# Two weight pieces of expert 0 in side places, the row fetch beside weight transfers, and decay products in 32-row groups

## The chip, the cores and the metric

The kernel runs on one core of one Trainium2 chip. The metric is the device time of one execution in microseconds, on that core. Everything is float32.

## The reference, cut to what matters

One layer of a step over 512 sample tokens and 128 prompt tokens, width 1024. First a trunk (normalisation with modulation, an input projection, gated linear attention beside spatial gating, an output projection), then a mixture of 16 experts in which each expert chooses its tokens:

```python
# trunk, the part that gives the decays (two directions, low rank 16)
p = h @ w_in
la_f = log_sigmoid(p[..., OFF_AF:OFF_AF + 16] @ wa2_f + ba_f) / 16
la_b = log_sigmoid(p[..., OFF_AB:OFF_AB + 16] @ wa2_b + ba_b) / 16
...
# experts: 64 sample rows and 16 prompt rows each
probs = softmax(xf @ router_w)
gates, idx = top_k(probs.T, cap)
xe = xf[idx]                                   # the row fetch
h = silu(xe @ w1) * (xe @ w3)                  # 1024 -> 2048, per expert
ye = (h @ w2) * gates
out = zeros.at[idx].add(ye)
```

The weights of one expert (w1, w3, w2) are 25.2 MB, so the 16 experts read 403 MB. What is called "decay pre-activation" here is the argument of the two `log_sigmoid`; it is called z in the kernel.

## The kernel before, in words

Each engine has its own program, written out by hand in its order; semaphores join them. Nothing is planned at run time. TensorE's results go to eight accumulator banks; a table of job names (`JOB`) gives each result its bank and its turn in that bank, and `wait_bank_free` makes TensorE wait until the bank's former result has been read (`stored`).

**The decay products (L940 to L961 on TensorE, L1784 to L1800 on VectorE).** `w_a` holds the 32 low-rank columns of the input projection, and `a_up` the two 16-row matrices of the second product, repeated in four groups of 32 rows. Job `aS` is the sample's first product: for each of the eight 128-row steps kt of the contraction one product of 128x32 weights with 512 columns, the group kt mod 4 of the result's 128 rows being used in turn, so that the rows hold four partial sums. `aP` is the same for the 128 prompt columns. VectorE copies both to `aT`; TensorE waits for both, and then the second product adds the four partial sums by itself, since `a_up` repeats its rows: four jobs `zS` (one for each head, 512 columns, 128 rows of contraction) and one job `zP` (the four heads of the prompt, 128 columns each). VectorE adds the bias of each head and leaves z in memory, for all 640 tokens. ScalarE then begins the logarithms (L1464), VectorE a run of row sums of the modulation weights (`sum_ada`, L1713), and TensorE the projections v and g (L843). The job before `zP` in its bank is `qkP` (the prompt's q and k), which ScalarE reads with 16 small instructions at L1457.

**The weights.** A ring of six places of 2 MB each holds weights (`chunk(slot)`). Places 0 to 2 belong to the trunk's projections until they have been read; places 3 to 5 hold q, k, v and other trunk data. An expert has 12 pieces m of 2 MB: w1 and w3 in turn for m = 0 to 7, w2 for 8 to 11. All are loaded by the DMA queue of SyncE (SP), in program order: an entry that waits holds all behind it. Piece m goes to place `EXPERT_SLOT[m % 6]`, and waits until the piece before it in that place has been read. For expert 0 (L623 to L633): m = 0, 1, 2 after the last attention output was read; m = 3 after the last modulation weights; m = 4 after the first half of the prompt's output projection (job `out`, ST, 0), but also after `gathered`, the arrival of expert 0's sample rows; m = 5 after the second half of it. From there on, m waits for piece m - 6.

**The end of the trunk.** Rows x (tiles of 128 tokens) and their normalised form xn2 (in `feat`) are saved to DRAM by the queue of GpSimd (POOL), tile after tile (`save_rows`: `acc_saved` for x, `xn2_saved` for xn2). The top-64 search on VectorE ends with the row numbers of the sample; POOL then fetches the 64 rows of 4 KB of expert 0 from DRAM (L730). Meanwhile TensorE does the prompt's output projection (L1117) and a few products that fill in (L1098). It then transposes the rows (L1236), and the experts begin (L1273 for w1 and w3, L1289 and L1300 for w2). In expert 0, the first five pieces are used twice: first for the sample rows, then for the prompt rows, which are known later; a piece's place is free after the second use. Rows of the later experts are fetched in three parts by L701 while the experts run, and each expert's result is added to DRAM (L749). From expert 1 on the experts run in loops, the last one outside.

Of the kernel before, what the change touches and what calls it, by code (L numbers as in the profile page):

```python
# [17 lines left out]
ALU = mybir.AluOpType  # L18
# [6 lines left out]
P = 128  # L25
D = 1024
KT = D // P
# [164 lines left out]
EXPERT_SLOT = [3, 4, 5, 2, 0, 1]  # L192
LOADS_BEFORE = [CHUNK_SLOT.count(s) for s in range(RING)]
EXPERT_LOADS = 12

def trunk_kernel(nc, x_prompt, x_sample, s0_f, s0_b, c, c_ctx, ada_w, ada_b, norm1_w, w_in, wa2_f, ba_f,
                 wa2_b, ba_b, gla_norm_w, sgu_norm_w, sgu_ws, sgu_bs, w_out, norm2_w, router_w, w1, w3, w2,
                 final_norm_w, table, pos_row, pos_col, y_prompt, y_sample, new_f, new_b):
    with ExitStack() as ctx:
        def sb(name, cols):  # L200
            return ctx.enter_context(nc.sbuf_tensor(name, [P, cols], F32))

        def sem(name):
            return ctx.enter_context(nc.semaphore(name))
# [21 lines left out]
        fold = sb("fold", P)[:]  # L226
        x = sb("x", TILES * D)[:].rearrange("p (t d) -> p t d", t=TILES)
        feat = sb("feat", TILES * D)
# [30 lines left out]
        a_up = both[:, 7680:8192].rearrange("p (h n) -> p h n", h=HEADS)  # L259
        aT = both[:, 8192:8832]  # L260
        w_a = both[:, 8832:9088].rearrange("p (k n) -> p k n", k=KT)
# [86 lines left out]
        psum_stored = [sem(f"psum_stored{b}") for b in range(BANKS)]  # L348
        slot_loaded = [sem(f"slot_loaded{s}") for s in range(RING)]
        extra_loaded = {name: sem(f"extra_loaded_{name}") for name in EXTRA}  # L350
        qk_pair_loaded = [sem(f"qk_pair_loaded{c}") for c in range(PAIRS - 1)]
# [119 lines left out]
        def wait_stored(eng, n):  # L471
            eng.wait_ge(psum_stored[n % BANKS], n // BANKS + 1)
# [30 lines left out]
        def chunk(slot):  # L503
            return ring[:, slot * CHUNK_F:(slot + 1) * CHUNK_F]
# [8 lines left out]

        def wait_expert_chunk(pe, m, expert):
            slot = EXPERT_SLOT[m % RING]
            pe.wait_ge(slot_loaded[slot], 16 * (LOADS_BEFORE[slot] + m // RING + 1) + expert * (16 * EXPERT_LOADS // RING))
            return chunk(slot)
# [48 lines left out]
        def _(sp):  # L566
# [7 lines left out]
            for c, (piece, loaded) in enumerate(first_pieces):  # L574
# [12 lines left out]
            def load_expert_chunk(m, expert):  # L587
                slot = EXPERT_SLOT[m % RING]
                if m < 8:
                    which, k2 = EXPERT_CHUNKS[m]  # L590
                    src = (w1, w3)[which][0, bass.ds(expert, 1)].rearrange("a (p k) n -> p (a k) n", p=P)[:, 2 * k2:2 * k2 + 2, :]
                    dst = chunk(slot).rearrange("p (k n) -> p k n", k=2)
                else:
                    src = w2[0, bass.ds(expert, 1)].rearrange("a (p k) n -> p (a k) n", p=P)[:, (m - 8) * 4:(m - 8) * 4 + 4, :]
                    dst = chunk(slot).rearrange("p (k n) -> p k n", k=4)
                sp.dma_start(dst, src).then_inc(slot_loaded[slot], 16)

# [25 lines left out]
            sp.wait_ge(o_ready, TILES)  # L623
            for m in range(RING):
                if m >= 3:
                    wait_trunk_chunk_read(sp, chunk_before(EXPERT_SLOT[m], len(TRUNK_CHUNKS)))
                if m == 4:
                    sp.wait_ge(gathered, 16)
                load_expert_chunk(m, 0)
            for m in range(RING, EXPERT_LOADS):  # L630
                wait_expert_chunk_read(sp, m - RING, 0)
                load_expert_chunk(m, 0)
            with sp.Fori(1, LAST) as expert:  # L633
                for m in range(EXPERT_LOADS):
                    wait_expert_chunk_read(sp, m - RING, expert)
                    load_expert_chunk(m, expert)
# [20 lines left out]
        def _(pool):  # L657
# [116 lines left out]
        def _(pe):  # L774
# [177 lines left out]
            for hd in range(HEADS):  # L952
                n = JOB["zS", hd]
                wait_bank_free(pe, n)
                filled(nc.tensor.matmul(bank(n), a_up[:, hd, :], aT[:, 0:SAMPLE], start=True, stop=True), n)
            n = JOB["zP",]
            wait_bank_free(pe, n)
            for hd in range(HEADS):
                mm = nc.tensor.matmul(bank(n)[:, hd * P:(hd + 1) * P], a_up[:, hd, :], aT[:, SAMPLE:TOK], start=True, stop=True)
            filled(mm, n)  # L960
# [304 lines left out]
            def expert_products(expert, first=False, last=False):  # L1265
# [13 lines left out]
                def up_chunk(which, k2):  # L1279
                    return wait_expert_chunk(pe, EXPERT_CHUNKS.index((which, k2)), expert).rearrange("p (k n) -> p k n", k=2)  # L1280

# [22 lines left out]
                def down_chunk(i):  # L1304
                    return wait_expert_chunk(pe, 8 + i, expert).rearrange("p (k n) -> p k n", k=4)

# [347 lines left out]
        def _(dve):  # L1654
# [128 lines left out]

            for name, lo, hi in (("aS", 0, SAMPLE), ("aP", SAMPLE, TOK)):  # L1784
                n = JOB[name,]
                wait_filled(dve, n)
                stored(nc.vector.tensor_copy(aT[:, lo:hi], bank(n)[:, 0:hi - lo]), n)
# [6 lines left out]
            n = JOB["zP",]  # L1794
            wait_filled(dve, n)
            for hd in range(HEADS):
                ins = nc.vector.tensor_scalar(z3[:, hd, SAMPLE:TOK], bank(n)[:, hd * P:(hd + 1) * P],
                                              vecs[:, V_BA + hd:V_BA + hd + 1], None, ALU.add)
            stored(ins, n)
            nc.vector.memset(ones, 1.0).then_inc(ones_ready, 1)  # L1800
# [486 lines left out]
```

## Time and profile before

| | us |
|---|---|
| median of 3 runs | 1336.98 (1335.88 to 1337.0) |
| the profiled execution | 1337.34 |
| its span, first to last instruction | 1335.5 |
| TensorE busy | 1319.6 (99%) |
| VectorE busy | 462.4 (35%) |
| ScalarE busy | 170.5 (13%) |
| GpSimd busy | 109.4 (8%) |

The profile is of one execution; times in it are counted from its first instruction. TensorE (PE) is shown with its weight loads apart (PEld). A full float32 product shows as two records, so the count of records is twice that of the products in the code. Records overlap, as products are pipelined: how long a group takes is best read from its start to the next group's start. The granted clock is a share of full speed (1.00 is 2.4 GHz, 0.50 is 1.2 GHz). The DMA share is the mean busy share of the 16 DMA engines; it can pass 1 a little in short stretches. "To landing" counts from a transfer's issue to its arrival.

### The profile page before, as it was taken

To read this page: it belongs to the slowest core of one execution; us is meant where nothing else is said; L and a number is where in the kernel's file an instruction comes from. 1 tells how busy PE (TensorE), PEld (TensorE's weight loads), DVE (VectorE), ACT (ScalarE), POOL (GpSimd) and SP (SyncE) were. 2 spreads that over 40 slices of the span, in tenths; PEclk is the share of its full clock that TensorE was granted. 3 is DMA by queue.
4 is the path that set the end of the run, shared out by engine and by line. 5 is a ranking of instruction groups with operands and counts; after the bars stand their busy time and mean duration, and the time that the engine had idled before them with its cause. 6 is when DMAs were issued, how large, how long until landed. Compare 5 with 4: busy or idle time off the path is not lost.

```text
span 1335.5 us, 24267 instructions
## 1 busy us (share of the span) xinstructions
PE 1319.6 (99%) x10761; PEld 469.9 (35%) x10761; DVE 462.4 (35%) x850; ACT 170.5 (13%) x277; POOL 109.4 (8%) x119
## 2 busy tenths in 40 slices
PE   8999999999999999999999999999999999999997
PEld 3544555554333333333333333333333333333332
DVE  3189886977130403122121214041221212130405
ACT  3443624123100000000000000000000000000002
POOL 0300000110110101010000001010101000000000
PEclk8999999999999999999999999999999999999999
DMA  9733731247799999999999999999999999999996
GB/s 315 254 126 134 252 118 34 78 159 287 285 425 419 424 420 414 431 415 431 415 427 419 427 420 426 420 423 422 415 430 416 428 418 427 420 425 421 427 408 248
DMA packets 64350, 470.88 MB, mean 353 GB/s; under 512 B 5686, under 2 KB 17795, under 8 KB 39739
## 3 DMA queue, kind: packets, MB, share of 16 engines
q1 hardware_dynamic: 57184, 451.56, 81.6%
q0 software_dynamic: 6320, 18.45, 4.5%
q8 instruction: 26, 0.43, 0.1%
q10 hardware_dynamic: 810, 0.37, 0.1%
q14 instruction: 10, 0.07, 0.0%
HBM read 456.99 MB, written 13.37 MB: 352 GB/s over the span
## 4 chain that ended last, share of the span: by engine, by line
PE 94%; DMA 2%; DVE 1%; SPq 1%; issue 1%; ACT 0%; POOLq 0%; POOL 0%; DVEq 0%
PE psum L1273 48%; PE psum L1289 16%; PE psum L1300 8%; PE psum L843 8%; PE psum L1117 4%; PE psum L885 2%; PE psum L1059 2%; DMA ring<-in_exp_w_dram 2%; PE psum L930 1%; PE psum L1069 1%; SPq L578 1%; DMA ring<-in_ada_w_dram 1%; PE psum L786 0%; PE psum L1023 0%; PE psum L1028 0%
## 5 line engine op out<-in xcount | busy, mean ns | idle before, releaser
L1273 PE MATMUL psum<-ring,both 128*32 128x512 f32 x6144 | 664.6, 593 | 0.6 <-issue 0.6
L1273 PEld LDWEIGHTS psum<-ring,both 128*32 128x32 f32 x6144 | 199.4, 110 | 457.5 <-issue 457.3
L2206 DVE TENSOR_TENSOR both<-both,psum 128x512 f32<-128x512 f32 x48 | 50.3, 1049 | 555.7 <-PE psum L1273 555.7
L1289 PE MATMUL psum<-ring,both 128*32 128x512 f32 x2048 | 231.3, 592 | 0.0
L1627 ACT ACTIVATE both<-psum 128x512 f32<-128x512 f32 x48 | 28.7, 597 | 934.0 <-PE psum L1273 934.0
L1289 PEld LDWEIGHTS psum<-ring,both 128*32 128x32 f32 x2048 | 66.6, 110 | 153.2 <-issue 153.2
L1300 PE MATMUL psum<-ring,both 128*32 128x512 f32 x1024 | 118.7, 592 | 0.1
L843 PE MATMUL psum<-ring,feat 128*128 128x512 f32 x240 | 104.3, 593 | 0.0
L701 POOL DMA_INDIRECT both<-xn_dram,both x45 | 49.5, 1100 | 579.3 <-DVE both L2217 569.8
L2236 DVE SCALAR_TENSOR_TENSOR both<-psum,both 64x512 f32<-64x512 f32 x32 | 24.0, 750 | 178.1 <-PE psum L1300 177.9
L1117 PE MATMUL psum<-ring,both 128*128 128x512 f32 x160 | 71.2, 596 | 0.0
L843 PEld LDWEIGHTS psum<-ring,feat 128*128 128x128 f32 x240 | 45.1, 190 | 55.2 <-issue 55.1
L1300 PEld LDWEIGHTS psum<-ring,both 128*32 128x32 f32 x1024 | 33.2, 110 | 76.9 <-issue 75.6
L1713 DVE SCALAR_TENSOR_TENSOR both<-ring,silu_c,both 128x512 f32<-128x512 f32 x88 | 58.8, 744 | 0.0
L749 POOL DMA_INDIRECT acc_dram<-both x15 | 22.0, 1467 | 267.2 <-DVE both L2251 267.2
L1117 PEld LDWEIGHTS psum<-ring,both 128*128 128x128 f32 x160 | 29.5, 190 | 32.9 <-issue 32.9
L2210 DVE STREAM_TRANSPOSE both<-both 128x512 f32<-128x512 f32 x48 | 34.2, 712 | 1.7
L885 PE MATMUL psum<-feat,ring 128*128 128x512 f32 x64 | 29.1, 597 | 0.0
L1059 PE MATMUL psum<-feat,ring 128*128 128x512 f32 x64 | 28.0, 595 | 0.0
L2217 DVE STREAM_TRANSPOSE both<-both 128x256 f32<-128x256 f32 x45 | 25.2, 616 | 0.0
L2251 DVE SCALAR_TENSOR_TENSOR both<-psum,both 64x512 f32<-64x512 f32 x30 | 22.5, 750 | 6.7 <-PE psum L1289 6.5
L2242 DVE TENSOR_TENSOR both<-both 32x512 f32<-32x512 f32 x32 | 21.8, 683 | 0.8
(312 smaller groups left out, 627.7 us busy)
## 6 DMA issues: line engine op xcount, KB each, us to landing
ring<-in_exp_w_dram SPq DMA_DIRECT2D x192, 2048.0 KB, 17.9
ring<-in_ada_w_dram SPq DMA_DIRECT2D x8, 2048.0 KB, 7.9
ring<-in_w_in_dram SPq DMA_DIRECT2D x4, 2048.0 KB, 11.1
ring<-in_ada_w_dram SPq DMA_DIRECT2D x6, 1024.0 KB, 11.6
ring<-in_w_out_dram SPq DMA_DIRECT2D x2, 2048.0 KB, 10.0
acc_dram<-x POOLq DMA_DIRECT2D x5, 512.0 KB, 3.0
xn_dram<-feat POOLq DMA_DIRECT2D x5, 512.0 KB, 5.7
x<-acc_dram SPq DMA_DIRECT2D x5, 512.0 KB, 18.1
```

The source lines that it names most:

```text
L701: pool.indirect_dma_start(out=xq[:, part, :], out_offset=None, in_=xn2_dram.rearrange("t (a n) -> (t a) n", a=4), in_offset=bass.IndirectO ...
L843: mm = nc.tensor.matmul(bank(n), hT[:, kt, t * P:(t + 1) * P], w[:, kt, :], start=(kt == 0), stop=(kt == KT - 1))
L885: return nc.tensor.matmul(bank(JOB["qkS", m]), w[:, kt, m * P:(m + 1) * P], hT[:, kt, 0:SAMPLE], start=(kt == 0), stop=(kt == KT - 1))
L1059: mm = nc.tensor.matmul(bank(n), w[:, kt, gr * P:(gr + 1) * P], hT[:, kt, 0:SAMPLE], start=(kt == 0), stop=(kt == KT - 1))
L1117: mm = nc.tensor.matmul(bank(n), mix, w[:, kt, :], start=(kt == 0), stop=(kt == KT - 1))
L1273: mm = nc.tensor.matmul(role_bank(role)[f4 * PART:(f4 + 1) * PART, :], xe[:, kt, part * PART:(part + 1) * PART], w[:, kt % 2, f4 * 512:(f4 ...
L1289: mm = nc.tensor.matmul(role_bank("Y_A")[at:at + PART, :], h[:, c, part * PART:(part + 1) * PART], w[:, f, half * 512:(half + 1) * 512], s ...
L1300: mm = nc.tensor.matmul(role_bank("Y_B")[at:at + PART, :], h[:, c, 2 * PART:PADDED], w[:, f + odd, half * 512:(half + 1) * 512], start=(c ...
L1627: role_stored(nc.scalar.activation(silu_h[:, r % 2, :], role_bank(role), ACT.Silu), role)
L1713: ins = nc.vector.scalar_tensor_tensor(sums[:, w, :], rows[:, kt, :], scale, sums[:, w, :], ALU.mult, ALU.add)
L2206: role_stored(nc.vector.tensor_tensor(h_rows[:, part, :].rearrange("p (c a) -> p a c", a=PART), silu_h[:, part % 2, :].rearrange("p (a c) ...
L2210: nc.vector.transpose(h[:, :, part * PART:(part + 1) * PART], h_rows[:, part, :].rearrange("p (c a) -> p c a", a=PART))\
```

## The change

- **Side places.** Pieces 6 and 7 of expert 0 no longer go to the ring: 6 goes into the place of x (tiles 0 to 3), 7 into that of xn2 (`feat`, tiles 0 to 3), each with its own semaphore. They may start when the rows there have been saved and read. The order in the queue becomes 0, 1, 2, 3, 4, 6, 5, 7, 8, ... The ring places of all later pieces move by two turns, and expert 1's loads stand apart from the loop.
- **The hold.** The wait for `gathered` moves from m = 4 to m = 8. POOL waits for `acc_saved` of the four sample tiles ahead of the row fetch.
- **Decay products.** `aS` becomes 32 products of 128 columns, one for each step kt and sample tile t; each tile has its own group of 32 rows of the result. `zS` becomes 16 products with 32 rows of contraction, one for each head and tile, a bank for each tile. TensorE waits for `aP`'s copy only ahead of `zP`. VectorE copies 128 columns for each of `aS` and `aP` and adds the biases with one instruction for each tile.

The diff, cut to its core:

```diff
+SIDE = {6: "x_rows", 7: "xn2_rows"}
+FIRST_ORDER = [0, 1, 2, 3, 4, 6, 5, 7, 8, 9, 10, 11]
+def place_of(m, expert):
+    turn = m if expert == 0 and m < RING else m - len(SIDE) if expert == 0 else m + EXPERT_LOADS - len(SIDE)
+    return EXPERT_SLOT[turn % RING]
...
+        side = {6: x_rows[:, 0:CHUNK_F], 7: feat[:, 0:CHUNK_F]}
+        def wait_expert_chunk(pe, m, expert, first=False):
+            if first and m in SIDE:
+                pe.wait_ge(side_loaded[m], 16)
+                return side[m]
...
             wait_filled(sp, JOB["o", TILES - 1])
             sp.wait_ge(o_ready, TILES)
-            for m in range(RING):
-                if m >= 3:
+            for m in FIRST_ORDER:
+                if m == 6:
+                    sp.wait_ge(acc_saved, 16 * ST)
+                    sp.wait_ge(xn2_ready, ST)
+                    wait_filled(sp, JOB["hT", ST - 1, 1])
+                elif m == 7:
+                    sp.wait_ge(xn2_saved, 16 * ST)
+                elif m >= 8:
+                    wait_expert_chunk_read(sp, m - 8, 0)
+                elif m >= 3:
                     wait_trunk_chunk_read(sp, chunk_before(EXPERT_SLOT[m], len(TRUNK_CHUNKS)))
-                if m == 4:
+                if m == 8:
                     sp.wait_ge(gathered, 16)
-                load_expert_chunk(m, 0)
-            for m in range(RING, EXPERT_LOADS):
-                wait_expert_chunk_read(sp, m - RING, 0)
-                load_expert_chunk(m, 0)
-            with sp.Fori(1, LAST) as expert:
+                load_expert_chunk(m, 0, first=True)
+            for m in range(EXPERT_LOADS):
+                if m < 2:
+                    wait_expert_chunk_read(sp, m + 4, 0)
+                else:
+                    wait_expert_chunk_read(sp, m - RING, 1)
+                load_expert_chunk(m, 1)
+            with sp.Fori(2, LAST) as expert:
...
             pool.wait_ge(xn2_saved, 16 * ST)
+            pool.wait_ge(acc_saved, 16 * ST)
             wait_stored(pool, JOB["slotsS",])
...
-            for name, lo, hi in (("aS", 0, SAMPLE), ("aP", SAMPLE, TOK)):
-                n = JOB[name,]
-                wait_bank_free(pe, n)
-                for i in range(2):
-                    for gr in range(4):
-                        kt = 4 * i + gr
-                        mm = nc.tensor.matmul(bank(n)[gr * PART:(gr + 1) * PART, 0:hi - lo], w_a[:, kt, :], hT[:, kt, lo:hi],
-                                              start=(i == 0), stop=(i == 1))
-                filled(mm, n)
+            n = JOB["aS",]
+            wait_bank_free(pe, n)
+            for kt in range(KT):
+                for t in range(ST):
+                    mm = nc.tensor.matmul(bank(n)[t * PART:(t + 1) * PART, 0:P], w_a[:, kt, :], hT[:, kt, t * P:(t + 1) * P],
+                                          start=(kt == 0), stop=(kt == KT - 1))
+            filled(mm, n)
...
             wait_stored(pe, JOB["aS",])
+            for t in range(ST):
+                wait_bank_free(pe, JOB["zS", t])
+            for hd in range(HEADS):
+                for t in range(ST):
+                    n, rows = JOB["zS", t], slice(t * PART, (t + 1) * PART)
+                    mm = nc.tensor.matmul(bank(n)[:, hd * P:(hd + 1) * P], a_up[rows, hd, :], aT[rows, 0:P], start=True, stop=True)
+                    if hd == HEADS - 1:
+                        filled(mm, n)
             wait_stored(pe, JOB["aP",])
-            for hd in range(HEADS):
-                n = JOB["zS", hd]
-                wait_bank_free(pe, n)
-                filled(nc.tensor.matmul(bank(n), a_up[:, hd, :], aT[:, 0:SAMPLE], start=True, stop=True), n)
             n = JOB["zP",]
             wait_bank_free(pe, n)
...
-            for hd in range(HEADS):
-                n = JOB["zS", hd]
-                wait_filled(dve, n)
-                stored(nc.vector.tensor_scalar(z3[:, hd, 0:SAMPLE], bank(n), vecs[:, V_BA + hd:V_BA + hd + 1], None, ALU.add), n)
...
+            for t in range(TILES):
+                n = JOB["zS", t] if t < ST else JOB["zP",]
                 wait_filled(dve, n)
+                stored(nc.vector.tensor_tensor(z3[:, :, t * P:(t + 1) * P], bank(n).rearrange("p (h n) -> p h n", h=HEADS),
+                                               vecs[:, V_BA:V_BA + HEADS, None].to_broadcast([P, HEADS, P]), ALU.add), n)
```

## Rows read from the trace of the kernel before

**Rows 1.** The page's busy times: us, share of the span, count of instructions.
```profile
PE 1319.6 (99%) x10761; PEld 469.9 (35%) x10761; DVE 462.4 (35%) x850; ACT 170.5 (13%) x277; POOL 109.4 (8%) x119
```

**Rows 2.** Windows, one expert turn: length, five engines' busy, clock, DMA share, GB/s.
```profile
399.80:461.60 61.80, 61.80 (x580) 18.72 (x576) 13.47 (x20) 1.79 (x3) 4.84 (x4) 1.00 1.01 422
```

**Rows 3.** Timeline of TensorE, last turn: start, busy us, engine, line, operation, tile, count.
```profile
1309.45 5.59 PE L1300 MATMUL psum<-ring,both 128*32 128x512 f32 x48
...
1314.86 3.62 PE L1289 MATMUL psum<-ring,both 128*32 128x512 f32 x32
```

**Rows 4.** Timeline of all engines, decay products and their readers.
```profile
68.03 4.52 ACT L1457 ACTIVATE ring<-psum 64x128 f32<-64x128 f32 x16 [2.61 <-PE psum L930]
...
68.36 2.36 PE L947 MATMUL psum<-feat,both 128*32 128x512 f32 x32
...
70.36 0.89 DVE L1787 COPY both<-psum 128x512 f32<-128x512 f32 x2 [16.45 <-PE psum L947]
...
71.34 3.67 PE L955 MATMUL psum<-both 128*128 128x512 f32 x8 [0.62 <-DVE both L1787]
...
74.85 1.05 PE L959 MATMUL psum<-both 128*128 128x128 f32 x8
...
75.74 8.75 PE L843 MATMUL psum<-ring,feat 128*128 128x512 f32 x20
...
77.11 2.35 ACT L1464 ACTIVATE both<-both 128x2560 f32<-128x2560 f32 x1 [3.94 <-DVE both L1797]
```

**Rows 5.** Timeline, nearest operations of the new shapes.
```profile
148.13 4.74 PE L986 MATMUL psum<-ring,both 64*128 64x128 f32 x80
...
306.13 0.65 PE L1146 MATMUL psum<-both,router_amp 128*32 128x128 f32 x16
...
306.24 0.69 DVE L1939 TENSOR_TENSOR both<-psum,both 128x512 f32<-128x512 f32 x1 [1.17 <-PE psum L1117]
...
306.59 0.60 PE L998 MATMUL psum<-feat,ones 128*32 128x512 f32 x2
...
307.57 0.28 DVE L1962 COPY consts<-psum 128x128 f32<-128x128 f32 x1
```

**Rows 6.** Timeline, VectorE's last row sum and the product that reads it.
```profile
134.68 9.36 DVE L1713 SCALAR_TENSOR_TENSOR both<-ring,silu_c,both 128x512 f32<-128x512 f32 x14
...
146.10 0.64 PE L832 MATMUL psum<-both,ones 128*32 128x256 f32 x8
```

**Rows 7.** Timeline, end of the trunk and start of expert 0.
```profile
314.44 9.61 PE L1117 MATMUL psum<-ring,both 128*128 128x512 f32 x22
...
327.50 0.98 POOL L730 DMA_INDIRECT both<-xn_dram,both  x1 [12.64 <-DVE both L2073]
...
331.58 1.09 PE L1236 MATMUL psum<-consts,both 64*128 64x64 f32 x8 [0.68 <-DMA both<-xn_dram,both]
...
333.25 3.31 PE L1273 MATMUL psum<-ring,both 128*32 128x512 f32 x16 [0.58 <-issue]
```

**Rows 8.** Windows around the row fetch, columns as in rows 2.
```profile
320.00:322.00 2.00, 2.00 (x6) 0.95 (x5) 1.86 (x9) 0.00 (x0) 0.00 (x0) 1.00 0.44 180
...
333.00:334.00 1.00, 0.75 (x4) 0.23 (x8) 0.97 (x4) 0.00 (x0) 0.00 (x0) 0.50 0.75 246
...
336.00:337.00 1.00, 1.00 (x27) 0.58 (x22) 0.00 (x0) 0.93 (x2) 0.78 (x2) 0.95 0.88 377
```

**Rows 9.** DMA issues: tiles, queue, operation, count, KB, us from issue to landing.
```profile
acc_dram<-x POOLq DMA_DIRECT2D x1, 512.0 KB, 11.3
...
both<-xn_dram,both POOLq DMA_INDIRECT x1, 4.0
...
both<-xn_dram,both POOLq DMA_INDIRECT x1, 2.9
...
both<-xn_dram,both POOLq DMA_INDIRECT x1, 7.2
...
both<-acc_dram,both POOLq DMA_INDIRECT x2, 9.4
```

More of the change, by code:

```diff
@@ L192, with loads_before @@
 EXPERT_SLOT = [3, 4, 5, 2, 0, 1]
-LOADS_BEFORE = [CHUNK_SLOT.count(s) for s in range(RING)]
 EXPERT_LOADS = 12
+SIDE = {6: "x_rows", 7: "xn2_rows"}
[3 more added lines that the diff above has]
+    return EXPERT_SLOT[turn % RING]
+def loads_before(m, expert):
+    slot = place_of(m, expert)
+    first = [place_of(i, 0) for i in range(EXPERT_LOADS) if i not in SIDE and (expert > 0 or i < m)]
+    own = [place_of(i, 1) for i in range(m)] if expert > 0 else []
+    return CHUNK_SLOT.count(slot) + first.count(slot) + own.count(slot)
 def trunk_kernel(nc, x_prompt, x_sample, s0_f, s0_b, c, c_ctx, ada_w, ada_b, norm1_w, w_in, wa2_f, ba_f,
@@ L226, in trunk_kernel @@
         fold = sb("fold", P)[:]
-        x = sb("x", TILES * D)[:].rearrange("p (t d) -> p t d", t=TILES)
+        x_rows = sb("x", TILES * D)
+        x = x_rows[:].rearrange("p (t d) -> p t d", t=TILES)
         feat = sb("feat", TILES * D)
@@ L259, in trunk_kernel @@
         a_up = both[:, 7680:8192].rearrange("p (h n) -> p h n", h=HEADS)
-        aT = both[:, 8192:8832]
+        aT = both[:, 8192:8192 + 2 * P]
         w_a = both[:, 8832:9088].rearrange("p (k n) -> p k n", k=KT)
@@ L349, in trunk_kernel @@
         slot_loaded = [sem(f"slot_loaded{s}") for s in range(RING)]
+        side_loaded = {m: sem(f"side_loaded_{name}") for m, name in SIDE.items()}
         extra_loaded = {name: sem(f"extra_loaded_{name}") for name in EXTRA}
@@ L512, in wait_trunk_chunk @@
             return chunk(slot).rearrange("p (k n) -> p k n", k=KT)
-        def wait_expert_chunk(pe, m, expert):
-            slot = EXPERT_SLOT[m % RING]
-            pe.wait_ge(slot_loaded[slot], 16 * (LOADS_BEFORE[slot] + m // RING + 1) + expert * (16 * EXPERT_LOADS // RING))
+        side = {6: x_rows[:, 0:CHUNK_F], 7: feat[:, 0:CHUNK_F]}
[3 more added lines that the diff above has]
+                return side[m]
+            at = 0 if first else 1
+            slot = place_of(m, at)
+            if first:
+                pe.wait_ge(slot_loaded[slot], 16 * (loads_before(m, at) + 1))
+            else:
+                per_expert = EXPERT_LOADS // RING
+                pe.wait_ge(slot_loaded[slot], 16 * (loads_before(m, at) + 1 - per_expert) + expert * (16 * per_expert))
             return chunk(slot)
@@ L586, in _, with load_expert_chunk @@
                     .then_inc(qk_pair_loaded[c] if c < PAIRS - 1 else slot_loaded[2], 16)
-            def load_expert_chunk(m, expert):
-                slot = EXPERT_SLOT[m % RING]
+            def load_expert_chunk(m, expert, first=False):
+                slot = place_of(m, 0 if first else 1)
+                place, loaded = (side[m], side_loaded[m]) if first and m in SIDE else (chunk(slot), slot_loaded[slot])
                 if m < 8:
@@ L940, in _ @@
             pe.wait_ge(wa_loaded, 16 * 9)
[L941 to L950 removed]
+            n = JOB["aS",]
[5 more added lines that the diff above has]
+            filled(mm, n)
+            n = JOB["aP",]
+            wait_bank_free(pe, n)
+            for i in range(2):
+                for gr in range(4):
+                    kt = 4 * i + gr
+                    mm = nc.tensor.matmul(bank(n)[gr * PART:(gr + 1) * PART, 0:P], w_a[:, kt, :], hT[:, kt, SAMPLE:TOK],
+                                          start=(i == 0), stop=(i == 1))
+            filled(mm, n)
+            wait_stored(pe, JOB["aS",])
+            for t in range(ST):
[5 more added lines that the diff above has]
+                    if hd == HEADS - 1:
+                        filled(mm, n)
             wait_stored(pe, JOB["aP",])
[L952 to L955 removed]
             n = JOB["zP",]
@@ L958, in _ @@
             for hd in range(HEADS):
-                mm = nc.tensor.matmul(bank(n)[:, hd * P:(hd + 1) * P], a_up[:, hd, :], aT[:, SAMPLE:TOK], start=True, stop=True)
+                mm = nc.tensor.matmul(bank(n)[:, hd * P:(hd + 1) * P], a_up[:, hd, :], aT[:, P:2 * P], start=True, stop=True)
             filled(mm, n)
@@ L1279, in up_chunk @@
                 def up_chunk(which, k2):
-                    return wait_expert_chunk(pe, EXPERT_CHUNKS.index((which, k2)), expert).rearrange("p (k n) -> p k n", k=2)
+                    return wait_expert_chunk(pe, EXPERT_CHUNKS.index((which, k2)), expert, first).rearrange("p (k n) -> p k n", k=2)
                 def down_sample(i, w):
@@ L1304, in down_chunk @@
                 def down_chunk(i):
-                    return wait_expert_chunk(pe, 8 + i, expert).rearrange("p (k n) -> p k n", k=4)
+                    return wait_expert_chunk(pe, 8 + i, expert, first).rearrange("p (k n) -> p k n", k=4)
                 if not first:
```

16 lines of the change are left out of this document (6 added, 10 removed).

## The prediction

> **What bounds the kernel now.** I read the busy shares first: TensorE works for 99% of the span, every other engine under 36% [rows 1]. Then the stages. One turn of the expert loop is 61.80 us, of which TensorE works 61.80 at granted clock 1.00, while the DMA engines show a share of 1.01 at 422 GB/s [rows 2]. A turn holds 576 products in half steps, so 0.1073 us each; no product waits for weights. The reader should see that DMA and TensorE are both full here, but that TensorE alone sets the pace. The last turn differs slightly: 48 records start at 1309.45 and the next group at 1314.86, 5.41 us where 48 x 0.1073 = 5.15 are due [rows 3]. So 0.26 us at most are lost to a late piece. What can change the time is therefore TensorE's idle or slowed time before expert 0, and that I read from two timelines: the decay products around 70 us [rows 4] and the end of the trunk, where the row fetch stands on the path [rows 7].
>
> **Decay products.** Before, the eight 512-column products and eight 128-column ones start at 68.36. VectorE copies both results from 70.36 to 71.25 and only then the four 512-column z products start, at 71.34; the prompt's z at 74.85; the v projection at 75.74 [rows 4].
>
> The new first part is 32 products of 128 columns, four column groups at a time: the same 4096 columns. The nearest row is the routing product of the same form, 16 records from 306.13 to the next start at 306.59, 0.029 us each [rows 5]; 64 records are 1.84 us, against 64 x 0.107 / 4 = 1.72 for the old form. That is 0 to 0.1 us more, and the copy of the sample part shrinks from 128x512 to 128x128, for which the prompt's own copy of about 0.3 us is the measure (0.28 us in the row of the logit copy) [rows 5]. So the sample part is stored near 68.36 + 1.84 + 0.2 + 0.28 = 70.7, and TensorE, which has the prompt's 16 records (0.46 us) in between, idles 0 to 0.2 us instead of 0.8.
>
> The z products turn from 4 with 128 rows and 512 columns into 16 with 32 rows and 128 columns, on four row groups and into four banks. No row shows four row groups together. Bounds: with no overlap 32 records x 0.107 = 3.43 us, as now; with the two row groups of the state products 4.74 / 80 = 0.059 us each [rows 5], so 1.9 us; with four, 0.9 us. I take 0.9 to 1.9, ending between 71.7 and 72.6.
>
> Then comes something that no row of a wait shows yet: the prompt's z goes into the bank that held the prompt's q and k, and ScalarE empties that from 68.03 for 4.52 us, to 72.55 [rows 4]. Now this is hidden, because z of the prompt starts at 74.85; afterwards it is late next. So prompt z cannot start before about 72.65 however fast the groups are. The v projection follows 0.89 us behind (75.74 - 74.85), at 73.54: **2.2 us gained**, with 0.5 if the row groups do not overlap, and at worst nothing.
>
> VectorE: the four z additions leave their pace-setter and become five adds from the accumulators of 0.69 us by the nearest row [rows 5], 72.0 to 75.4; ScalarE then starts at 75.4 instead of 77.11 [rows 4], 1.7 us earlier. VectorE's run of sums, which ends with row sums at 134.68 + 9.36 = 144.04, moves by these 1.7 us to 142.3; the product that reads it stands at 146.10 and moves to 143.9 [rows 6]. Cover remains 1.6 us, so the whole 2.2 us reach the end of the trunk.
>
> **Weights of expert 0.** Before, four pieces are fetched, then the queue holds until the rows of the first expert have come. The share falls to 0.44 in 320 to 322, so the four end near 320.9 [rows 8], and the row fetch, issued at 327.50, runs on idle DMA engines and lands in 4.0 us [rows 7, 9]. TensorE takes the rows at 331.58 and starts expert 0 at 333.25 [rows 7].
>
> Times are given on the old clock, as all of it moves by the same 2.2 us. The fifth piece (m=4) now goes out when its slot is read, six records into the group at 314.44, so near 317.1 [rows 7]. The first side piece (m=6) waits for the rows of the fourth tile to be saved, a save issued near 308 that takes 11.3 us [rows 9], so 319.3. The sixth (m=5) waits until the group that ends near 324.0 is done, and the second side piece follows at once. A piece of 2.10 MB takes 5.0 us at 422 GB/s [rows 2]. Queued behind the four, they run 320.9 to 325.9, to 330.9, to 335.9 and to 340.9. The waits in the DMA queue before m=6 and m=7 hold nobody: behind them stand m=5 (not due before 324) and m=8, whose slot is free only in expert 0's second pass. The fetch's added wait for the saved rows (319.3) is past by 327.5.
>
> So the row fetch now runs in the middle of full queues. Its price: a later fetch of 128 rows of 1 KB lands in 2.9 us on idle engines and 7.2 on full ones [rows 9], 4.3 more. Spread evenly, that fetch has 8 rows for each of the 16 engines, and this one, of 64 rows, 4. If every own row waits for one transfer of weights, the extra is half, 2.2 us; if the wait is per fetch, all of 4.3. At the end of the kernel two fetches, one as large as this, land in 9.4 us [rows 9], 5.4 more than 4.0. Below, the fetch could lose nothing, if it goes ahead of the weights. Ends 0 and 5.4; I take **3.0**, between the two readings of the nearest pair.
>
> The Trainium skill, "DMA: Bandwidth & Descriptors", section "Queues, rings and completion order", says an engine takes turns between the queues that have work, but only at the end of a packet, typically 9 to 17 descriptors. If one weight piece's share of an engine is such a packet, the fetch waits for it once, whatever its number of rows; that is the second rival, which is priced from rows. The trace's 4.3 us fits both readings, since the fetches that it shows on full engines all have the same 8 rows an engine.
>
> While TensorE waits longer, the clock also costs. Now it is granted 0.50 at 333 (the lower level, 1.2 GHz) and 0.95 on the mean of 336 to 337 [rows 8]; the first 16 expert records are busy for 3.31 us [rows 7], where 16 x 0.1073 and the last one's end (3.62 - 32 x 0.1073 = 0.19 [rows 3]) make 1.9: 1.4 lost. With 3 us more of idling, the eight transposes of the fetched rows (1.09 us [rows 7]) fall under the low clock as well, and the return may come later: between -1.4 (it does not fall) and +2.5 us; I take **+0.8**, the transposes at half speed.
>
> What do the early pieces buy? No expert product of expert 0 waits for weights now, so nothing there. But the two side pieces are read without a new load being released, so the queues catch up by two pieces, and the 0.26 us of the last turn go: **0.2 us gained**. The longer list of loads in the DMA queue's program costs nothing on TensorE's path.
>
> **Sum.** -2.2 + 3.0 + 0.8 - 0.2 = +1.4 us on the profiled execution's 1337.34 us (span 1335.5 and 1.8 around it): 1338.7. The median of the runs is 1336.98, 0.36 below that execution, so **1338.4 us**. This is within 0.2% (2.7 us), which is about what a measurement of this kernel can tell from no change.
>
> **Rivals.**
> 1. *The fetch is not slowed.* For it: it is small and comes from another queue. Against it: every fetch in the expert stage lands in over 7 us. Then -2.2 - 0.2 = -2.4: 1334.6 us, still just within 0.2%. Chance 0.15.
> 2. *The fetch waits once for whole pieces* (slower). Place: the wait of TensorE before the transposes; price 4.3 to 5.4 on the fetch and 1.5 to 2 on the clock, less 2.4: +3.4 to +5, so 1340.4 to 1342.0. It decides slower once fetch and clock together exceed 5.1 us. For it: the 9.4 us landings. Against it: only half the rows. Chance 0.25.
> 3. *The row groups do not overlap*: the decay part gives 0.5 us, the sum is +3.1, 1340.1. For it: four groups were never seen together; against it: two groups do overlap at 0.059. Chance 0.06.
> 4. *Early weights do pay*, because expert 0 or 1 loses time that the records hide: against it stand the 61.80 us of work in 61.80. Chance 0.06, 1333 or below.
>
> My forecast keeps 0.48, between 1336 and 1340. Range 1334.8 to 1342.0: from rival 1 to the upper end of rival 2. Faster by over 0.2% (below 1334.3): rival 4 and part of rival 1, 0.12. Slower (above 1339.7): rivals 2 and 3 and the forecast's upper edge, 0.33. Same: 0.55.
>
> **What would show it.** Prompt z starting about 0.1 us behind ScalarE's last copy of the prompt's k, and v near 73.5: the decay part. VectorE's end of sums still ahead of its product. The row fetch issued near 325.3, its landing over 6 us, a DMA share near 1 from 318 to 338: the contention. A clock of 0.50 under the transposes. Expert turns of 61.80 unchanged, and shorter landings of weight pieces. I am wrong if the fetch lands in about 4 us (then faster), if it takes 9 us or the clock stays low for more than 4 us of work (then slower), or if the expert turns themselves change.

## The result and the profile after

After: 1342.86 us median of 6 runs (1341.70 to 1343.84). Before, on the same chip: 1336.89 us, 6 runs (1335.13 to 1338.34). The ratio is 1.0045 with a 95% interval of 1.0034 to 1.0056: the change costs about 6 us. The forecast was 1338.4 with a range up to 1342.0. The profiled execution took 1342.62 us, its span 1340.8, 5.3 more than before; TensorE works less than it did [rows 1], so the time went into waiting.

The page's busy times of the kernel after:

```profile
PE 1317.5 (98%) x10833; PEld 470.9 (35%) x10833; DVE 461.0 (34%) x847; ACT 170.4 (13%) x277; POOL 109.2 (8%) x119
```

The decay products, timeline of all engines of the kernel after (start, busy us, engine, line, operation, tiles, count, and in brackets the idle time before and what ended it):

```profile
67.81 4.51 ACT L1508 ACTIVATE ring<-psum 64x128 f32<-64x128 f32 x16 [2.62 <-PE psum L971]
...
68.14 1.96 PE L986 MATMUL psum<-feat,both 128*32 128x128 f32 x64
...
70.16 0.73 DVE L1838 COPY both<-psum 128x128 f32<-128x128 f32 x2 [16.48 <-PE psum L986]
...
70.51 1.17 PE L1003 MATMUL psum<-both 32*128 32x128 f32 x32
...
72.47 1.13 PE L1010 MATMUL psum<-both 128*128 128x128 f32 x8 [0.79 <-ACT ring L1508]
...
73.43 8.75 PE L884 MATMUL psum<-ring,feat 128*128 128x512 f32 x20
...
74.82 2.34 ACT L1515 ACTIVATE both<-both 128x2560 f32<-128x2560 f32 x1 [1.88 <-DVE both L1844]
```

Against [rows 4]: the 32 z records take 1.17 us where the eight took 3.67. The prompt's z (L1010) then waits 0.79 us for ScalarE's copies, the new late one that was foreseen. The v projection stands at 73.43 (73.54 forecast), 2.3 us earlier, of which 0.2 was already there: ScalarE's copies begin at 67.81 instead of 68.03. The decay part gives 2.1 us.

Next, TensorE's timeline of the kernel after at the gating products:

```profile
151.21 7.13 PE L1110 MATMUL psum<-feat,ring 128*128 128x512 f32 x16 [0.66 <-DMA ring<-in_w_in_dram]
```

and the chain of waits of the kernel after, 140 to 152 us (start, us, what):

```profile
139.69 2.59 PE psum L884 x6
142.28 0.02 issue
142.30 8.87 DMA ring<-in_w_in_dram
151.16 0.04 issue
151.21 1.13 PE psum L1110 x2
```

A wait that was not there before: the gating projection u waits 0.66 us for its weights. They are loaded into the place of the g weights, whose last reader (L884) ends at 142.28. That reader had moved 2.3 us forward; the first u products would have moved as much. Before, the load went out at 144.61, landed 7.9 us later and the first u product stood at 152.79: a margin of 0.3 us.

The end of the trunk and the start of expert 0, timeline of the kernel after:

```profile
325.94 0.98 POOL L771 DMA_INDIRECT both<-xn_dram,both  x1 [12.67 <-DVE both L2119]
...
336.65 1.14 PE L1287 MATMUL psum<-consts,both 64*128 64x64 f32 x8 [7.34 <-DMA both<-xn_dram,both]
...
338.38 3.64 PE L1324 MATMUL psum<-ring,both 128*32 128x512 f32 x16 [0.58 <-issue]
...
342.51 1.90 PE L1324 MATMUL psum<-ring,both 128*32 128x512 f32 x16
```

Windows of the kernel after (columns as in rows 2):

```profile
331.00:332.00 1.00, 0.00 (x0) 0.00 (x0) 0.00 (x0) 0.00 (x0) 0.00 (x0) 1.00 0.96 291
...
333.00:334.00 1.00, 0.00 (x0) 0.00 (x0) 0.00 (x0) 0.00 (x0) 0.00 (x0) 0.50 1.06 360
...
342.00:343.00 1.00, 1.00 (x26) 0.70 (x20) 0.23 (x1) 0.06 (x1) 0.00 (x0) 0.80 0.97 377
```

DMA issues of the kernel after, 323 to 335 us:

```profile
acc_dram<-x POOLq DMA_DIRECT2D x1, 512.0 KB, 14.3
...
both<-xn_dram,both POOLq DMA_INDIRECT x1, 10.7
```

The row fetch goes out 1.56 us earlier than in [rows 7] and lands in 10.7 us instead of 4.0 [rows 9]. TensorE idles 7.34 us and takes the rows at 336.65, 5.07 later. In this idling the granted clock falls from 1.00 to 0.50 (1.2 GHz). From the transposes to the second group of 16 expert records it is 5.86 us (336.65 to 342.51); before it was 5.23 (331.58 to 336.81).

DMA queues in one-microsecond stretches (packets, MB, share of the 16 engines; q1 carries weights, q0 the fetch and, in the kernel after from about 334 us on, also the save that GpSimd issues behind it). After, 329 to 330 us (only q1) and 330 to 331:

```profile
q1 hardware_dynamic: 41, 0.48, 111.4%
...
q1 hardware_dynamic: 20, 0.31, 80.1%
q0 software_dynamic: 14, 0.06, 15.3%
```

and before, 329 to 330 us, then 505 to 519 us, where three of the later fetches of 128 rows of 1 KB lie, and the DMA issues of the whole execution before, additions of the experts' results:

```profile
q0 software_dynamic: 40, 0.16, 65.8%
...
q0 software_dynamic: 144, 0.39, 7.1%
...
acc_dram<-both POOLq DMA_INDIRECT x15, 10.2
```

Before, packets of the fetch, issued at 327.50, run from 329.2 on: a lead of 1.7 us. After, issued at 325.94, the first is seen past 330, 4.3 us later, and from there they come singly between weight packets. In the trace the fetch ends with sixteen packets of 4 bytes: after, fifteen are through by 335.1 and the last at 336.2.

The last turn, TensorE's timeline of the kernel after:

```profile
1315.15 5.33 PE L1351 MATMUL psum<-ring,both 128*32 128x512 f32 x48
1320.30 3.62 PE L1340 MATMUL psum<-ring,both 128*32 128x512 f32 x32
```

48 records in 5.15 us, where [rows 3] had 5.41. But the gap of 0.26 us is not in every execution without side places. TensorE's timeline of the decay part alone (second run, below):

```profile
1309.76 5.36 PE L1310 MATMUL psum<-ring,both 128*32 128x512 f32 x48
1314.93 3.62 PE L1299 MATMUL psum<-ring,both 128*32 128x512 f32 x32
```

That is 5.17 us. Of the five executions without side places three have 5.15 to 5.17 and two 5.41 and 5.50; all eight with them have 5.15. So it is not shown that the side places brought this gain. The parts add up on TensorE's end: -1.6 (decay less u's wait) + 6.7 (fetch) + 0.6 (clock) - 0.3 (last turn) = +5.4; the span grew by 5.3.

### The profile page after: what moved, and what is told of

Same layout as the page of the kernel before. It is cut to its first block, busy times and chain, and to the rows that moved or that the text cites. A ratio compares the mean times of both kernels' runs of the same rounds, so it can differ in the third digit from the quotient of the medians.

```text
span 1340.8 us, 24395 instructions
## 1 busy us (share of the span) xinstructions
PE 1317.5 (98%) x10833; PEld 470.9 (35%) x10833; DVE 461.0 (34%) x847; ACT 170.4 (13%) x277; POOL 109.2 (8%) x119
## 4 chain that ended last, share of the span: by engine, by line
PE 94%; DMA 2%; DVE 1%; SPq 1%; issue 1%; ACT 0%; POOLq 0%; POOL 0%; DVEq 0%
PE psum L1324 49%; PE psum L1340 16%; PE psum L1351 8%; PE psum L884 8%; PE psum L1168 4%; PE psum L926 2%; PE psum L1110 2%; DMA both<-xn_dram,both 1%; DMA ring<-in_w_in_dram 1%; DMA ring<-in_ada_w_dram 1%; PE psum L971 1%; PE psum L1120 1%; SPq L606 1%; PE psum L827 0%; PE psum L1074 0%
## 5 line engine op out<-in xcount | busy, mean ns | idle before, releaser
L1324 PE MATMUL psum<-ring,both 128*32 128x512 f32 x6048 | 654.6, 593 | 0.6 <-issue 0.6
L1324 PEld LDWEIGHTS psum<-ring,both 128*32 128x32 f32 x6048 | 196.3, 110 | 450.3 <-issue 449.8
L1340 PE MATMUL psum<-ring,both 128*32 128x512 f32 x2048 | 231.3, 592 | 0.0
L1340 PEld LDWEIGHTS psum<-ring,both 128*32 128x32 f32 x2048 | 66.6, 110 | 153.2 <-issue 153.2
L1351 PE MATMUL psum<-ring,both 128*32 128x512 f32 x1024 | 118.5, 592 | 0.0
L884 PE MATMUL psum<-ring,feat 128*128 128x512 f32 x240 | 104.3, 593 | 0.0
L884 PEld LDWEIGHTS psum<-ring,feat 128*128 128x128 f32 x240 | 45.1, 190 | 55.2 <-issue 55.1
L1351 PEld LDWEIGHTS psum<-ring,both 128*32 128x32 f32 x1024 | 33.3, 110 | 76.6 <-issue 76.6
## 6 DMA issues: line engine op xcount, KB each, us to landing
ring<-in_exp_w_dram SPq DMA_DIRECT2D x190, 2048.0 KB, 11.7
ring<-in_ada_w_dram SPq DMA_DIRECT2D x6, 1024.0 KB, 11.7
ring<-in_w_out_dram SPq DMA_DIRECT2D x2, 2048.0 KB, 10.9
```

The source lines that it names most:

```text
L884: mm = nc.tensor.matmul(bank(n), hT[:, kt, t * P:(t + 1) * P], w[:, kt, :], start=(kt == 0), stop=(kt == KT - 1))
L1324: mm = nc.tensor.matmul(role_bank(role)[f4 * PART:(f4 + 1) * PART, :], xe[:, kt, part * PART:(part + 1) * PART], w[:, kt % 2, f4 * 512:(f4 ...
L1340: mm = nc.tensor.matmul(role_bank("Y_A")[at:at + PART, :], h[:, c, part * PART:(part + 1) * PART], w[:, f, half * 512:(half + 1) * 512], s ...
L1351: mm = nc.tensor.matmul(role_bank("Y_B")[at:at + PART, :], h[:, c, 2 * PART:PADDED], w[:, f + odd, half * 512:(half + 1) * 512], start=(c ...
```

## The experiments

Unless said otherwise, the ratio is to the kernel before on the same chip. The questions: is the fetch the whole loss; what in the fetch costs; and where the rest of the decay gain went. "Hold" means the wait for `gathered` in SyncE's queue.

**The decay part alone**, in the kernel before (the `aS`, `zS` and VectorE edits of the diff, nothing else).

> The kernel before with the decay part of the change alone; weights of expert 0 held as before. Theory A (the loss is the row fetch on full queues): v projection near 73.5, the fetch lands in 4.0 us as before, expert 0 starts 1.5 to 2.3 us earlier, time 1.5 to 2.3 us below before (ratio 0.9985). Theory B (the decay part loses what it gains, in a wait for the weights of the u projection or later): v near 73.5 but expert 0 no earlier, ratio 1.000. For the wait for u: 0.7 us if it belongs to the earlier arrival, 0 if it was an accident of one execution.

1336.49 us in 11 runs, ratio 0.9996 [0.9987, 1.0005]. In its trace v is at 73.34, the u weights cost 0.57 us, the fetch lands in 4.0 again and expert 0's products start 1.8 us earlier. By times alone this run decided nothing. Run again with others:

> The decay part alone once more, on the same chip as the version with the u halves, since its first timing (ratio 0.9996, 0.9987 to 1.0005) could not tell 1.8 us of gain, which its trace shows, from none. Theory A with D: 1 to 2 us below before, 0.5 us above what the u halves give.

1335.16 us, 0.9984 [0.9975, 0.9993], with 1.0 us of waiting for the u weights. By the two ratios the decay part gives 0.5 to 2.1 us.

**The hold back ahead of the fifth piece**, in the kernel after.

```diff
-                if m == 8:
+                if m == 4:
                     sp.wait_ge(gathered, 16)
```

> The changed kernel with the wait for the row fetch put back ahead of piece 4, so that pieces 4, 6, 5 and 7 are all held; side places and decay part stay. Theory A: the fetch lands in 4.0 us again, TensorE does not idle, time 1.5 to 2.5 us below before (ratio 0.9985), and the last turn loses no 0.26 us. Theory C (the side places themselves cost, by their order or by weights in x and xn2): still 3 us or more above before, or expert turns longer than 61.80.

1342.1 us, 1.0044 [1.0029, 1.0058]: no better than the kernel after, though the first fetch lands in 4.0 us again. TensorE's timeline of this kernel shows where the loss went:

```profile
329.53 1.09 PE L1287 MATMUL psum<-consts,both 64*128 64x64 f32 x8 [0.71 <-DMA both<-xn_dram,both]
331.20 1.92 PE L1324 MATMUL psum<-ring,both 128*32 128x512 f32 x16 [0.58 <-issue]
...
353.45 1.06 PE L1312 MATMUL psum<-consts,both 16*128 16x16 f32 x8 [4.55 <-DMA both<-xn_dram,both]
354.44 5.94 PE L1324 MATMUL psum<-ring,both 128*32 128x512 f32 x28
```

L1312 transposes expert 0's prompt rows, which a second fetch brings. The four pieces held back go out between 329.55 and 331.16, one of them landing only after 27.1, and now stand beside that second fetch, which takes 8.6 us. The save of the prompt rows that it waits for takes 10.8 us, as in the kernel before. TensorE idles 4.55 us, the granted clock falls to 0.50, and the next 28 records take 5.94 us where 28 x 0.107 + 0.2 = 3.2 are due: 2.7 us more. So the theory that only the first fetch loses fell: the released transfers collide with whatever comes next.

**The hold ahead of the first side piece**: the fifth piece unheld.

```diff
-                if m == 8:
+                if m == 6:
                     sp.wait_ge(gathered, 16)
```

> The changed kernel with the wait for the row fetch ahead of piece 6: piece 4 goes early, 6, 5 and 7 are held. Piece 4 should be in 1 to 2 us before the fetch is issued. Theory A: the fetch lands in 4.0 to 4.5 us, time as with all four held, within 0.5 us. If the fetch also suffers from a piece that has just ended (a state of the queue and not the transfers beside it), it lands in over 6 us.

1337.39 us, 1.0006 [0.9997, 1.0015]. First fetch 4.0 us; 2.27 us of waiting at L1312:

```profile
352.76 1.05 PE L1312 MATMUL psum<-consts,both 16*128 16x16 f32 x8 [2.27 <-DMA both<-xn_dram,both]
```

One piece less in the way, half of the second wait, and the granted clock stays at 1.00 behind it: 4.7 us less than with all four held, where the same time was expected. Here the save of the prompt rows takes 12.3 us and the second fetch 4.9; the wait for them uses up the decay gain.

**The hold removed from the kernel before**, six ring places and no side places.

```diff
-                if m == 4:
-                    sp.wait_ge(gathered, 16)
                 load_expert_chunk(m, 0)
```

> The kernel before with the wait for the row fetch taken out and nothing else: pieces 4 and 5 go early, there are no side places. Piece 5 should run until about 331 on the old clock, the fetch is issued at 327.5. Turn by turn (each own row waits for weight packets, after a lead of some 3 us): the fetch's first packets come when piece 5 is nearly through, landing 5 to 7 us, time 1 to 3 us above before. Waiting for all pieces issued ahead of it: it lands about when piece 5 does, 4 to 5 us, time at most 1 us above.

1339.77 us, 1.0025 [1.0015, 1.0035]. The fetch, issued at 327.24, lands in 6.5 us. The queues in 329 to 330 us (only q1), then the first line of 330 to 331:

```profile
q1 hardware_dynamic: 31, 0.51, 118.5%
...
q0 software_dynamic: 55, 0.21, 61.3%
```

On most engines the weights end near 330.3, and the fetch's first packet stands there, 3.0 us after the issue instead of 1.7. Fifteen of its sixteen last packets are through by 331.7. One weight packet still runs until 332.6, and the fetch's sixteenth stands only at 333.3: that sets the landing, 2.5 us later than before. So the fetch loses 1.3 us at its start to weights that were there first, and the rest with a single late engine. This is nearest to the turn by turn theory (5 to 7 us); the time, 2.9 us above before, lies within its 1 to 3.

**Only 16 of the 64 rows fetched**, in the kernel after (the other 48 stay as memory holds them): one data packet for each engine in place of four.

```diff
-            pool.indirect_dma_start(out=xe_rows[0:CAP_S, :], ..., ap=slot_first_s[0:CAP_S, 0:1], ...
+            pool.indirect_dma_start(out=xe_rows[0:16, :], ..., ap=slot_first_s[0:16, 0:1], ...
```

> The changed kernel with the first fetch cut from 64 rows to 16 (rows 16 to 63 of expert 0's sample are left as they were in memory). Theory T1 (a lead of about 4 us before the fetch's first packet on full engines, then one weight packet per own packet): one row per engine in place of four, landing 6 to 7.5 us instead of 10.7. Theory T2 (the fetch waits until the weights that were issued ahead of it have landed): landing 9 us or more, as with 64 rows.

The DMA issues of this kernel:

```profile
both<-xn_dram,both POOLq DMA_INDIRECT x1, 8.4
```

The first packet comes past 330, as in the kernel after (issue 325.88), TensorE waits 5.1 us; 1341.22 us in one run. Neither theory's number: a quarter of the packets takes away 2.3 us, not 5 and not nothing. Part of the price hangs on the packets, (10.7 - 8.4) / 3 = 0.8 us each by the landings. By the last packets (fifteen through by 332.1 here and 335.1 in the kernel after, the sixteenth at 333.2 and 336.2) it is 1.0 each. The lead does not hang on them.

**Weights in smaller packets**, in the kernel after: pieces 5, 6 and 7 each as two halves with runs of 4 KB.

```diff
-                sp.dma_start(dst, src).then_inc(loaded, 16)
+                if first and m in (5, 6, 7):
+                    for half in range(2):
+                        own = slice(1024 * half, 1024 * (half + 1))
+                        sp.dma_start(dst[:, :, own], src[:, :, own]).then_inc(loaded if half == 1 else part_loaded, 16)
...
```

> The changed kernel with pieces 5, 6 and 7 of expert 0 each loaded as two halves of 1024 columns, so in runs of 4 KB and not 16 KB; 64 rows fetched. T1: a turn costs a 4 KB packet and not 16 KB, so the turns take 1 to 1.5 us instead of 5, and the lead is shorter if it is a number of packets: landing 5 to 8 us. T2: bytes ahead are the same, landing near 10.7 us.

```profile
both<-xn_dram,both POOLq DMA_INDIRECT x1, 8.3
```

Its DMA issues: 8.3 us. Issue at 329.29, first packet at 333.5: the lead is 4.2 us still; after it the rows come faster. (One run, 1343.29 us; this execution stood 3.4 us later already at the issue, so only the landing is used.) So in these single executions the turns depend on the size of the weight packets, and the lead does not.

**TensorE kept busy while it waits**, in the kernel after.

```diff
+            spare_products("XS", (0,), 11)
             pe.wait_ge(gathered, 16)
```

> The changed kernel with 11 more filling products of 384 columns ahead of TensorE's wait for the fetch, so that it does not idle while it waits; nothing else moves. It tells the fetch's price from the clock's. If the low clock costs what the records say (the first 16 expert records 3.4 us in place of 1.7, the routing product and the transposes some 0.8 more), the clock stays at 1.00, TensorE starts the transposes when it did and the time falls by 2 to 2.5 us against the changed kernel, so 3 to 4 us above before. If the whole loss is the fetch, the time does not move.

1341.37 us, 1.0032 [1.0023, 1.0042]; the fetch takes 10.9 us, as in the kernel after. TensorE's timeline of this kernel:

```profile
329.60 7.26 PE L1149 MATMUL psum<-consts 128*128 128x384 f32 x22
337.38 1.09 PE L1288 MATMUL psum<-consts,both 64*128 64x64 f32 x8 [0.53 <-DMA both<-xn_dram,both]
339.06 1.92 PE L1325 MATMUL psum<-ring,both 128*32 128x512 f32 x16 [0.58 <-issue]
340.77 0.65 PE L1197 MATMUL psum<-both,router_amp 128*32 128x128 f32 x16
341.21 1.93 PE L1325 MATMUL psum<-ring,both 128*32 128x512 f32 x16
```

The granted clock is 1.00 in 331, 333 and 335 us. From the transposes to the second group it is 3.83 us (337.38 to 341.21), against 5.86 in the kernel after: the low clock costs 2.0 us there, of which 5.23 - 3.83 = 1.4 stood in the kernel before. The medians are 1.5 us apart, less than the 2 to 2.5 expected, and the two intervals overlap; the trace shows the size better.

**Both fetches kept free**, in the kernel after: the sixth piece waits for the first fetch, the side pieces for the second.

```diff
-FIRST_ORDER = [0, 1, 2, 3, 4, 6, 5, 7, 8, 9, 10, 11]
+FIRST_ORDER = [0, 1, 2, 3, 4, 5, 6, 7, 8, 9, 10, 11]
...
-                if m == 8:
+                if m == 5:
                     sp.wait_ge(gathered, 16)
+                if m == 6:
+                    sp.wait_ge(gathered_p, 16)
```

> The changed kernel with its loads spread around both row fetches of expert 0: piece 4 early, piece 5 behind the first fetch (sample rows), pieces 6 and 7 into their side places only behind the second (prompt rows). Theory A2 (the loss is whichever fetch runs beside weight transfers, the side places cost nothing by themselves): both fetches land in about 4 us and 3 us, TensorE waits at neither, last turn without the 0.26 us; time 0 to 2 us below before, as with the decay part alone. Theory C (side places or the new order cost by themselves): 2 us or more above before with both fetches undisturbed.

1335.74 us, 0.9989 [0.9979, 0.9999]. Neither fetch is waited for beyond what was waited before (0.70 us at the first, none at the second), and the loss of the kernel after is gone. So the loss was the weight transfers beside the fetches, shown by removing them. The u weights still cost 0.8 us.

**The u weights in two halves**, added to the decay part alone: the first four contraction steps wait only for the first half.

```diff
+                if (name, col) == ("in", COL_U):
+                    sp.dma_start(dst[:, 0:4, :], src[:, 0:4, :]).then_inc(u_half_loaded, 16)
+                    sp.dma_start(dst[:, 4:8, :], src[:, 4:8, :]).then_inc(slot_loaded[slot], 16)
...
+                pe.wait_ge(u_half_loaded, 16)
                 for kt in range(KT):
+                    if kt == 4:
+                        wait_trunk_chunk(pe, CHUNK_OF["in", COL_U])
```

> The kernel before with the decay part, and the weights of the u projection loaded as two halves, of which the products of the first four steps wait for the first only. Theory D (0.5 to 0.7 us of the decay gain goes into the wait for these weights): the wait of 0.5 to 0.7 us ahead of the first u product is gone, the rows of expert 0 are fetched 2.2 us earlier than before instead of 1.6; time 0.5 us below that of the decay part alone. Rival: the two halves take longer than one load and the wait stays.

1334.64 us, 0.9987 [0.9978, 0.9996]. No wait at u; TensorE's timeline of this kernel:

```profile
145.64 4.74 PE L1002 MATMUL psum<-ring,both 64*128 64x128 f32 x80
150.31 7.13 PE L1078 MATMUL psum<-feat,ring 128*128 128x512 f32 x16
```

The groups follow without a gap. Expert 0's products start at 330.69, 2.6 us before [rows 7], of which 0.4 was there already ahead of the decay products. The span is 1331.5, 4.0 less than before, of which 1.4 is the clock: the first 16 expert records take 1.92 us here. By times the halves can't be told from the decay part alone (0.9987 against 0.9984 in its second run), though 0.5 us was expected between them; only the trace shows their gain.

**Both fetches free and the u weights in halves**, in the kernel after.

> The changed kernel with its loads around both row fetches (5 behind the first, 6 and 7 behind the second) and the u weights in two halves: all three waits that the runs showed are taken away at once. Theory A2 with D: both fetches land in 3 to 4 us, no wait for u, time 2 to 3 us below before (ratio 0.998) and the last turn without its 0.26 us. If the side places cost anything by themselves it stays level with before.

1334.5 us in 12 runs, 1337.0 for before, ratio 0.9977 [0.9967, 0.9987]: faster than both kernels. TensorE's timeline of this kernel:

```profile
330.23 1.09 PE L1298 MATMUL psum<-consts,both 64*128 64x64 f32 x8 [0.72 <-DMA both<-xn_dram,both]
331.90 1.92 PE L1335 MATMUL psum<-ring,both 128*32 128x512 f32 x16 [0.58 <-issue]
...
1306.71 5.33 PE L1362 MATMUL psum<-ring,both 128*32 128x512 f32 x48
1311.86 3.62 PE L1351 MATMUL psum<-ring,both 128*32 128x512 f32 x32
```

The last turn keeps its 5.15 us, and the clock did not fall in this execution. Whether the side places still bring anything cannot be told: the interval overlaps with that of the decay part with halves, and the last turn has 5.15 us without them too.

## Why the prediction was wrong

- **Decay products: right.** Row groups overlap, 32 records in 1.17 us, within the bounds of 0.9 to 1.9; prompt z waits for ScalarE as said; v 0.11 us from the forecast.
- **"So the whole 2.2 us reach the end of the trunk": failed, by 0.6 us.** VectorE's sums were followed, but not the load of u, which TensorE itself releases and which needs 8 to 9 us. It is no other engine's work, and the 0.3 us of margin were on no row shown. The trace with the halves settles this: the wait goes, and from the decay products to the issue of the fetch TensorE gains 2.1 us, the whole of it.
- **The row fetch: the step that failed.** Mechanism right, contention with weight transfers; size wrong: 3.0 taken, 5.4 as the upper end, 6.7 measured. Two errors made most of it. First, rows were counted where packets count. The 144 packets of three later fetches carry 3 x 128 KB = 0.39 MB: 96 of 4 KB with data, and 48 of 4 bytes, 16 for each fetch. So a later fetch has 2 data packets for each engine, not 8, and expert 0's fetch has 4, twice as many, not half. Second, "for each row" and "once for each fetch" were put as alternatives, with the value between them; they add. The part that is paid once is the lead, 4.2 to 4.3 us in the four executions whose weights go on (kernel after, 16 rows, smaller packets, TensorE kept busy) against 1.7 on idle engines; the 16 rows show the part that goes by packets (0.8 to 1.0 us each).
- **Both parts stood in the trace of the kernel before:** from 383 us on, fourteen groups of later fetches and fifteen additions of 80 rows of 4 KB have their first packet 4.4 to 4.8 us after the issue. The first fetch of a group lands in 7.2 us with 2 data packets for each engine, an addition in 10.2 with 5: 1.0 for each packet. By that a fetch of 4 would land in some 9.2 us, 5.2 more than 4.0 (an estimate, as an addition also reads what it adds to). That is still 1.5 short of the 10.7.
- **The 6.7 us taken apart:** the first packet comes 2.6 us later (4.3 against 1.7 after the issue); from there to the landing it takes 6.4 us against 2.4, 4.0 more. Of the 6.4, four turns of 0.8 to 1.0 are 3.1 to 4.0, and one engine ends 1.1 behind the others; the rest is not resolved, and these sizes are of single executions.
- **The second rival** (the fetch waits once for whole pieces) came nearest in time, 1340.4 to 1342.0, but its mechanism does not show: packets of the fetch stand one by one among the weights' from 330 us on, and fifteen of sixteen shares are through by 335.1. The Trainium skill, "DMA: Bandwidth & Descriptors", section "Queues, rings and completion order", has an engine switch between queues at the end of a packet of typically 9 to 17 descriptors; the turns agree with the trace, packets of that size do not, as single 4 KB packets of the fetch stand between weight packets. The lead of 4 us before the first one is not explained by turns at single packets. (The prediction's remark that all fetches on full engines have the same 8 rows an engine overlooked the additions and the fetches at the end.)
- **The clock: right in kind**, +0.63 against +0.8. **The last turn: right in number**, 0.26 against 0.2, but the reason, that the queues catch up by two pieces, is not shown: three of five executions without side places have the short turn too. Expert turns stay as they were; weight pieces land in 11.7 us instead of 18.1.

Open: what the fetch does in its lead of over 4 us on full engines, as neither fewer rows nor smaller weight packets shortened it, and only the end of the weights did (3.0 us in the unheld ring); and why u's load takes about 1 us longer in the kernel after (8.87 against 7.9).

## What to carry to other kernels

A small transfer that the path waits for paid twice among full queues here, a lead before its first packet (4.2 to 4.8 us against 1.7) and a turn for each packet (0.8 to 1.0 us); read the number of packets from the queue rows, not from the rows of the tile, and add the two. Both can be read beforehand from transfers of the same queue that already run on full engines. A hold that protects such a transfer may only be moved after looking at every waited-for transfer behind it, since the released bulk lands on the next one. And when work is moved forward, follow also the loads that this same work releases: they move with it and their landing time does not shrink.

## What the hardware did that was not expected

- The fetch of 64 rows of 4 KB took 4.0 us on idle engines, 6.5 where weights ran only during its lead and on one engine a little longer, 8.4 with a quarter of its rows, 8.3 beside 4 KB weight packets and 10.7 in the kernel after.
- Four row groups together: 1.17 / 32 = 0.037 us for a record of 128 columns. One that uses all rows takes 0.107 for 512 columns, and the prompt's z, 128 columns on all rows, takes 0.89 / 8 = 0.11 [rows 4]: the gain is in the row groups.
- The granted clock fell to 0.50 in the idling before expert 0 in the kernels before and after, but the first 16 expert records took 1.92 us, full speed, in five other executions, four of them with no filling (holds ahead of the fifth piece and of the side piece, the decay part with halves, and the last version), and 3.0 to 3.3 in the two of the decay part alone and the version with both fetches free. What decides it stays open; it is 1.4 us, and the single runs of the kernel before spread by more than the decay part is worth.
